# Two layers on eight cores: norm vectors with x, a place of its own for the third slab, natural slabs as pairs 512 wide, gates through Sigmoid, another slab first in layer 2

## The edit

It has five parts.

1. The norm vectors ride with x: the input `xT` has 72 more columns ahead of its 2048, the first of the two transfers takes them along, and GpSimd copies them to `gains` for the later norms. The first norm reads them where they land. Two more warming matmuls on TensorE (28 for 26).
2. The third slab has a place of its own (`third_slab`, the memory of a tile used later, `E1`), so its transfer waits for nothing and is issued behind slab 1, ahead of `x`.
3. The 16 natural slabs are 8 pairs. Each pair covers 512 output columns; its first slab holds the first half of the inner dimension, its second the other half. A slab is 2 token tiles x 4 inner tiles x 3 = 24 matmuls of 512 columns, and a pair fills two banks. Both are copied out behind the second slab. In the last pair the first bank is copied when its own token tile is done.
4. `gate_copy` of the four gate slabs evicts through Sigmoid, and the Sigmoid over all four is gone.
5. In layer 2 the slab for the compression comes first and is used as the norm's tiles come out, the small one second. The first three slabs have banks 0, 1 and 2.

```diff
@@ slabs in pairs
+        def pair_bank(s, t):
+            return 2 * (s // 2 % 2) + t
+
+        def natural_half(pe, s, src, read, tile_done=None):
+            w = weights_of(s % RING, KD // 2)
+            pe.wait_ge(split_ready, s + 1)
+            for t in range(NT):
+                if s % 2 == 0:
+                    pe.wait_ge(bank_read, read + s - BANKS + t + 1)
+                for i in range(KD // 2):
+                    k = KD // 2 * (s % 2) + i
+                    mm = three(pe, psum[:, pair_bank(s, t), :], [v[:, k, t * P:(t + 1) * P] for v in src],
+                               [v[:, i, :] for v in w], k == 0, k == KD - 1)
+                if t == 0 and tile_done is not None:
+                    mm.then_inc(tile_done, 1)
+            mm.then_inc(slab_used, 1)
...
@@ SyncE, head
-                sp.dma_start(gains[:, :, :], ins["gains"]).then_inc(first_landed[0], 16)
-                for i in range(2):
-                    sp.dma_start(xT[:, 4 * i:4 * i + 4, :], ins["xT"][:, 4 * i:4 * i + 4, :]).then_inc(first_landed[i], 16)
+                for i, part_ in enumerate((slice(0, GAINS + 4 * T), slice(GAINS + 4 * T, GAINS + KD * T))):
+                    sp.dma_start(xT_in[:, part_], ins["xT"][:, part_]).then_inc(first_landed[i], 16)
...
-                state["fed"] = 1
-                feed(sp, 0)
+                sp.dma_start(ring[:, 1, :], w_stream[1, :, :]).then_inc(slab_landed[1], 16)
+                sp.dma_start(third_slab[:, :], w_stream[2, :, :]).then_inc(first_landed[3], 16)
+                state["fed"] = 3
...
@@ GpSimd, head
+                pool.wait_ge(first_landed[0], 16)
+                pool_chain.step(pool, pool.tensor_copy(gains[:, :, :].rearrange("p g k -> p (g k)"), xT_in[:, 0:GAINS]))
...
@@ TensorE
-                keep_warm(pe, 26, 7)
+                keep_warm(pe, 28, 7)
...
-                project(pe, N_WIN_TURNED, N_WIN_NATURAL - 2, natural_slab, src_in, before=N_WIN_TURNED)
+                for s in range(N_WIN_TURNED, n_win - 2):
+                    natural_half(pe, s, src_in, state["banks"])
...
-                    project(pe, n_win - 2 + i, 1, natural_slab, src_in, before=n_win - 2 + i)
+                    natural_half(pe, n_win - 2 + i, src_in, state["banks"], qk_turned if i == 1 else None)
...
@@ ScalarE
-                split_hi(act, 2)
+                act.wait_ge(first_landed[3], 16)
+                act.wait_ge(slab_used, 1)
+                act.activation(wH[:, 0, :], third_slab[:, :], ACT.Copy).then_inc(hi_ready, 1)
+                act.sem_inc(slab_landed[0], 16)
...
-                    only_copy(act, proj, 0, s)
+                    if s % 2 == 1:
+                        for t in range(NT):
+                            if s < n_win - 1 or t == 1:
+                                act.wait_ge(slab_used, s + 1)
+                            else:
+                                act.wait_ge(qk_turned, 5)
+                            act.activation(proj[:, s - 1:s + 1, t * 256:(t + 1) * 256],
+                                           psum[:, pair_bank(s, t), :].rearrange("p (a c) -> p a c", a=2),
+                                           ACT.Copy).then_inc(bank_read, 1)
...
@@ gates, ScalarE and VectorE
-                    gate_copy(act, SIG_HG + t, GATE_BANKS[t])
+                    gate_copy(act, SIG_HG + t, GATE_BANKS[t], ACT.Sigmoid)
...
-                act.wait_ge(bank_read, gates_read + 4)
-                act.activation(gates(0), gates(0), ACT.Sigmoid).then_inc(sig_ready, 1)
...
-                dve.wait_ge(sig_ready, 2)
+                dve.wait_ge(bank_read, gates_read + 4)
...
@@ layer 2, TensorE
+                for c in range(2):
+                    out_, cols_ = psum[:, W2_BANK[SL_C], c * T:(c + 1) * T], slice(c * P, (c + 1) * P)
+                    for k in range(KD):
+                        pe.wait_ge(norm_hi, KD * last_norm.n + k + 1)
+                        for half in range(2):
+                            pe.matmul(out_, w[half][:, k, cols_], inH[:, k, :], start=(k == 0 and half == 0), stop=False)
+                    for k in range(KD):
+                        last_norm.wait_lo(pe, k | 1)
+                        mm = pe.matmul(out_, w[0][:, k, cols_], inL[:, k, :], start=False, stop=(k == KD - 1))
                 mm.then_inc(slab_used, 1)
...
+                one(SL_SMALL, small_slab)
+                last_norm.spread(pe, all_ones[:, :], last_diag, 5)
+                mix_norm.sum(pe, 6)
                 mix_norm.turn(pe, 6)
                 one(SL_SW, turned_slab)
...
@@ host: how the weights are laid out
+    def pairs(w):
+
+        return w.reshape(2, KD // 2, P, -1, 512).transpose(3, 0, 2, 1, 4).reshape(-1, P, SLAB)
```

More of the change, by code:

```diff
@@ L373, in build @@
         rawL = nc.alloc_sbuf_tensor_at("raw_lo", [P, KD, T], F32R, offset=at_gate_slab(4))
-        xT = nc.alloc_sbuf_tensor_at("xT", [P, KD, T], F32, offset=at_gate_slab(8))
+        GAINS = 9 * KD
+        xT_in = nc.alloc_sbuf_tensor_at("xT_in", [P, GAINS + KD * T], F32, offset=at_gate_slab(8))
+        xT = xT_in[:, GAINS:].rearrange("p (k t) -> p k t", t=T)
+        first_gain = lambda k: xT_in[:, k:k + 1]
         src_raw = (rawH, rawL)
@@ L602, in lo @@
                     dve.wait_ge(hi, k + 1)
-                    dve.scalar_tensor_tensor(out=dst[1][:, k, :], in0=xT[:, k, :], scalar=gains[:, 0, k:k + 1],
+                    dve.scalar_tensor_tensor(out=dst[1][:, k, :], in0=xT[:, k, :], scalar=first_gain(k),
                                              in1=dst[0][:, k, :].bitcast(F32), op0=ALU.mult, op1=ALU.subtract)\
@@ L622, in _ @@
                 split_lo(dve, 1)
-                split_lo(dve, 2)
+                dve.wait_ge(hi_ready, 3)
+                dve.tensor_tensor(wL[:, 0, :], third_slab[:, :], wH[:, 0, :].bitcast(F32), ALU.subtract)\
+                   .then_inc(split_ready, 1)
                 dve.wait_ge(rstd_ready, state["x_root"])
@@ L804, in _ @@
                 for i in (2, 3):
-                    gate_copy(act, SIG_HG + i, GATE_BANKS[i])
-                act.wait_ge(bank_read, gates_read + 4)
-                act.activation(gates(0), gates(0), ACT.Sigmoid).then_inc(sig_ready, 1)
+                    gate_copy(act, SIG_HG + i, GATE_BANKS[i], ACT.Sigmoid)
                 split_hi(act, SIG_GA + 1)
@@ L1618, in one @@
                 def one(sl, kind):
-                    project(pe, s_w2 + sl, 1, kind, src_in, before=sl, banks=W2_BANKS)
+                    pe.wait_ge(split_ready, s_w2 + sl + 1)
+                    if sl > SL_SW:
+                        pe.wait_ge(bank_read, copied_slabs(sl - 2))
+                    kind(pe, (s_w2 + sl) % RING, W2_BANK[sl], src_in).then_inc(slab_used, 1)
                 for t in range(NT):
@@ L1627, in _ @@
                 w = weights_of(s_w2 % RING, KD)
-                for k in range(KD):
-                    pe.wait_ge(norm_hi, KD * last_norm.n + k + 1)
-                    for half in range(2):
-                        pe.matmul(psum[:, s_w2 % W2_BANKS, 0:T], w[half][:, k, 0:P], inH[:, k, :],
-                                  start=(k == 0 and half == 0), stop=False)
-                for k in range(KD):
-                    last_norm.wait_lo(pe, k | 1)
-                    mm = pe.matmul(psum[:, s_w2 % W2_BANKS, 0:T], w[0][:, k, 0:P], inL[:, k, :],
-                                   start=False, stop=(k == KD - 1))
-                mm.then_inc(slab_used, 1)
-                s_c = s_w2 + SL_C
-                pe.wait_ge(split_ready, s_c + 1)
-                w = weights_of(s_c % RING, KD)
-                for c in range(2):
-                    for k in range(KD):
-                        mm = three(pe, psum[:, s_c % W2_BANKS, c * T:(c + 1) * T],
-                                   [v[:, k, c * P:(c + 1) * P] for v in w], [v[:, k, :] for v in src_in], k == 0, k == KD - 1)
-                    if c == 0:
-                        last_norm.spread(pe, all_ones[:, :], last_diag, 5)
-                        mix_norm.sum(pe, 6)
-                mm.then_inc(slab_used, 1)
+                for c in range(2):
[7 more added lines that the diff above has]
+                        mm = pe.matmul(out_, w[0][:, k, cols_], inL[:, k, :], start=False, stop=(k == KD - 1))
+                mm.then_inc(slab_used, 1)
+                one(SL_SMALL, small_slab)
+                last_norm.spread(pe, all_ones[:, :], last_diag, 5)
+                mix_norm.sum(pe, 6)
                 mix_norm.turn(pe, 6)
@@ L2454, in lay_out @@
     sec = lambda *n: np.concatenate([w_in[:, D * i:D * (i + 1)] for i in n], axis=1)
-    parts = [cols(sec(0, 1)), cols(sec(4, 5, 2, 6)), cols(sec(3, 7, 8)),
+    parts = [cols(sec(0, 1)), pairs(sec(4, 5, 2, 6)), cols(sec(3, 7, 8)),
              cols(a["w_hg_out"][0]), cols(a["w_sb_out"][0]), cols(a["w_o"][0])]
```

52 lines of the change are left out of this document (24 added, 28 removed).

## The program it belongs to

```python
h = rms_norm(x, norm1_gain)
hq, hf, hi, hg, sq, sk, sv, ga, gb = split_cols(h @ w_in, IN_SPLITS)   # nine parts, 1024 wide each
o_hg = rms_norm(hgrn2_mixer(hq, hf, hi, lower_bounds), hg_out_norm)
y_hg = (o_hg * sigmoid(hg)) @ w_hg_out
y_sb = stick_breaking(rms_norm(sq), rms_norm(sk), sv) @ w_sb_out
x = x + (sigmoid(ga) * y_hg + sigmoid(gb) * y_sb) @ w_o
x = x + (silu(gate) * up) @ w_ffn_out              # gate, up from rms_norm(x) @ w_ffn_in
# layer 2
hn = rms_norm_2(x, norm_mix)
gq, gk, gv, gr, glr, nq, kc, vc, ks, vs, kw, vw, ng = split(hn @ w_in_2)   # kc, vc go through a compression
...
```

## The kernel as it stood

| | us |
|---|---|
| median of 3 runs (lowest, highest) | 786.46 (785.55, 793.52) |
| profiled execution, own time | 788.27 |
| its span, slowest core (6) | 786.5 |
| its span, fastest core (0) | 777.7 |
| TensorE matmul busy on core 6 | 720.1 (92%) |
| VectorE busy | 465.7 (59%) |
| ScalarE busy | 333.6 (42%) |
| GpSimd busy | 85.2 (11%) |

### One profiled run, no edit

The page is one execution under the profiler, slowest core; times in us unless marked ns, Lnnn a source line. Parts: engine busy times, 40 slices in busy tenths (PEclk is TensorE's granted clock), DMA queues, the critical chain, the costliest instruction groups (busy, mean ns, idle before and its releaser), DMA issues. The chain is left out here.

```text
span 786.5 us, 13159 instructions; the slowest of 8 cores (777.7 to 786.5 us)
## 1 busy us (share of the span) xinstructions
PE 720.1 (92%) x5704; PEld 624.1 (79%) x5704; DVE 465.7 (59%) x687; ACT 333.6 (42%) x390; POOL 85.2 (11%) x122
## 2 busy tenths in 40 slices
PE   7999999999899999999999999999899898259775
PEld 7999999989888889999999999887788575123221
DVE  4575688776555647656767676455736112876443
ACT  4455566324599966354433434333446111010000
POOL 0500006001000000000000000103220001514310
PEclk8999999999999999999999999999999988555555
DMA  7655554433323345446997765557769994599995
GB/s 217 214 193 182 169 197 171 162 107 107 112 104 107 108 138 184 161 162 214 282 305 234 240 222 177 197 193 249 255 203 326 338 347 156 174 333 342 342 344 181
DMA packets 25065, 166.19 MB, mean 211 GB/s; under 512 B 3373, under 2 KB 3925, under 8 KB 5808
## 3 DMA queue, kind: packets, MB, share of 16 engines
q1 hardware_dynamic: 19392, 129.09, 49.0%
q0 software_dynamic: 5600, 36.25, 14.0%
q10 hardware_dynamic: 16, 0.01, 0.0%
HBM read 165.20 MB, written 0.14 MB: 210 GB/s over the span
## 5 line engine op out<-in xcount | busy, mean ns | idle before, releaser
L145 DVE TENSOR_TENSOR wL<-ring,wH 128x2048 fp32r<-128x2048 f32 x87 | 199.3, 2291 | 129.7 <-ACT wH L137 127.8
L137 ACT ACTIVATE wH<-ring 128x2048 fp32r<-128x2048 f32 x86 | 164.3, 1911 | 160.6 <-PE psum L151 124.2
L149 PE MATMUL psum<-inH,wH 128*128 128x256 f32 x720 | 205.9, 286 | 4.9 <-DVE wL L145 4.0
L150 PE MATMUL psum<-inL,wH 128*128 128x256 f32 x720 | 203.5, 283 | 0.0
L151 PE MATMUL psum<-inH,wL 128*128 128x256 f32 x720 | 203.5, 283 | 0.0
L149 PEld LDWEIGHTS psum<-inH,wH 128*128 128x128 f32 x720 | 137.8, 191 | 7.4 <-DVE wL L145 5.5
L150 PEld LDWEIGHTS psum<-inL,wH 128*128 128x128 f32 x720 | 137.9, 192 | 0.0
L151 PEld LDWEIGHTS psum<-inH,wL 128*128 128x128 f32 x720 | 137.8, 191 | 0.0
L149 PE MATMUL psum<-wH,inH 128*128 128x256 f32 x368 | 105.8, 288 | 0.6 <-DVE wL L145 0.4
L151 PE MATMUL psum<-wH,inL 128*128 128x256 f32 x368 | 104.6, 284 | 0.0
L150 PE MATMUL psum<-wL,inH 128*128 128x256 f32 x368 | 104.6, 284 | 0.0
(11 more groups left out here) (493 smaller groups left out, 1056.3 us busy)
## 6 DMA issues: line engine op xcount, KB each, us to landing
ring<-in_w_stream SPq DMA_DIRECT2D x87, 1024.0 KB, 4.9
own_ring<-in_w_own SPq DMA_DIRECT2D x15, 1024.0 KB, 13.8
ring<-in_w_own SPq DMA_DIRECT2D x4, 1024.0 KB, 19.2
own_late_h<-in_w_own SPq DMA_DIRECT2D x4, 1024.0 KB, 17.1
own_late_l<-in_w_own SPq DMA_DIRECT2D x3, 1024.0 KB, 13.4
w<-in_cmp_w POOLq DMA_DIRECT2D x2, 1024.0 KB, 11.4
x<-in_w_own SPq DMA_DIRECT2D x2, 1024.0 KB, 8.5
xT<-in_xT SPq DMA_DIRECT2D x2, 512.0 KB, 7.4
```

The source lines that it names most:

```text
L137: act.activation(wH[:, slot, :], ring[:, slot, :], ACT.Copy).then_inc(hi_ready, 1)
L145: dve.tensor_tensor(wL[:, slot, :], ring[:, slot, :], wH[:, slot, :].bitcast(F32), ALU.subtract).then_inc(split_ready, 1)
L149: pe.matmul(out_, lhs[0], rhs[0], start=start, stop=False)
L150: pe.matmul(out_, lhs[0], rhs[1], start=False, stop=False)
```

## A guess before measuring

TensorE, running slab after slab on slowest core 6, was taken as the bound. Terms -0.4 - 1.4 - 1.0 - 2.56 + 0.3 - 0.3 = -5.4 took 786.5 to 781.1 us; forecast's own range 778.5 to 783, wider range 776.5 to 785.5.

## Measured

The kernel now needs 0.65% less time.

| | before | after |
|---|---|---|
| median of 17 runs each, in turns on one chip (lowest), us | 788.84 (785.55) | 782.87 (780.57) |
| ratio after / before, 95% interval | | 0.9935 [0.9911, 0.9958] |
| profiled execution, own time, us | 788.27 | 781.89 |
| its span, slowest core, us | 786.5 (core 6) | 780.2 (core 2) |

The account below looks back on a forecast made before the run.

Parts of the forecast that it names:

- Vectors with x: Head: xT issued 0.44 us sooner, all on the path less 0.08 for 36 KB more; -0.4 us, bounds 0 and -0.9.
- Third slab's place: Head: third slab and x land some 10 us sooner, removing TensorE's 1.37 us wait; -1.4 us on core 6.
- Clock in the head: Head, core 6: shorter pause behind the warming matmuls keeps the granted clock higher; -1.0 us, bounds 0 and -1.9.
- Natural slabs: 16 natural slabs: 24 matmuls of 512 columns take 5.60 us a slab instead of 5.76; -2.56 us, other side -3.3.
- The wait at the keys: Natural stage: the second copy delays the queries' scaling, so TensorE waits about 0.3 us before turning keys; bounds 0 and +0.5.
- The fixed cost: Natural slabs: by the skill's 2.5 ns per warm matmul, 384 fewer give 0.96 us, not 2.56; an estimate of 782.7.
- the rival in which the columns alone count (784.5): Natural slabs: wide matmul gives nothing and a slower strided copy adds 0.8; -2.0 us in all, 784.5, chance 0.08.
- Gates: Gate stage: without the 1.91 us Sigmoid, ScalarE's copy of the next gate slab ends last; -0.3 us, bounds 0 and -0.5.
- Layer 2: First slabs of layer 2: compression slab first fills a wait but the third slab starts as now; 0, bounds -0.5 and +0.5.
- The new wait of over 1 us: Layer 2, sign of being right: TensorE waits over 1 us behind the small slab, the third slab starting as now.
- the head that gives nothing: Head: x and third slab land no earlier and the clock falls as before; -3.0 us in all, 783.5, chance 0.13.
- the good end (778.5): Whole kernel: clock stays up, issue -0.9, layer 2 gives 0.5, lower matmul pitch; -8.0 us, 778.5, chance 0.15.

Follow-up runs that it names:

- only_ride: Kernel before with only the norm vectors riding with x and 28 warming matmuls; no usable time, first matmul 12.4 us, TensorE waits from 14 to 62 us 1.6.
- only_place: Kernel before with only the third slab's own place; no usable time, first matmul 12.8 us, TensorE waits from 14 to 62 us 0.0.
- only_pairs: Kernel before with only the natural slabs paired, 512 columns wide; 782.98 us, ratio 0.9956 [0.994, 0.9972].

## Review

### Why the prediction was right or wrong

The total is near (0.65% measured, 0.7% forecast), but partly by luck, because misses of both signs cancel. On core 6, by the steps of the sum:

- *Vectors with x, -0.4*: -0.13. The step that failed is "the whole 0.44 is on the path". xT came 1.85 sooner, more than its issue moved, and then slab 0's own transfer was last. I had named what sets ScalarE's start, and not asked what is second. `only_ride` shows the same. In the mean of the cores the first matmul did not move, so the -0.13 itself is within what the cores vary by.
- *Third slab's place, -1.4*: -1.4, and W is 0 on all cores (`only_place`). Over the 32 cores of kernels without this part it was 2.1 in the mean, so core 6 had less than the usual to win.
- *Clock in the head, -1.0*: -1.1. From the first matmul to the first natural slab core 6 takes 50.15 before (62.73 - 12.58) and 47.63 after, 1.4 of the difference the wait. That this term was met is in part luck of the core: without the waits the eight cores take 48.3 in the mean before and 47.8 after, and the clock falls in the head on seven of the eight both times.
- *Natural slabs, -2.56, with +0.3 for the pairs*: -3.25 together. The size of the first was off: 5.53 a slab, not 5.60, which is 3.7 for 16. I took the row of the same operation from another stage, though the row of this stage tells more: 256 columns cost 0.120 and 512 cost 0.2267, so 256 more columns cost 106.7 ns, which is one each cycle at 2.4 GHz, and 13.3 ns of either matmul are left over. Of the 11.06 us of a pair 10.88 are 48 steps of 0.2267; most of the other 0.18 stands where a new pair begins. The wait at the keys was 0.57 and not 0.3, another of 0.2 stands ahead of the second pair. These give 3.7 - 0.6 - 0.2 = 2.9; the last 0.3 to the 3.25 was not followed up.
- *The fixed cost*: `only_pairs` shows 3.25 for the pairs, so the rival in which the columns alone count (784.5) falls. The Trainium skill, "TensorE: Matmul & The Clock Gate", section "Wait — 56ns, not 53.3ns?", gives about 2.5 ns for a warm matmul, by which the pairs would have won an estimated 0.96. The trace does not agree: it shows 13.3 ns and 3.25 us.
- *Gates, -0.3*: -0.8 on core 6, -0.7 in the mean. The chain was right (0.27 sooner). Left out was that the way out of the block is shorter when ScalarE meets last (0.44) than when VectorE does (0.91 to 0.95).
- *Layer 2, 0*: +2.7 on core 6, +1.0 in the mean of the cores. The new wait of over 1 us came as forecast, and the low part of the third slab starts 11.8 behind the selection, where it started 11.5. What failed is the conclusion that the same start means the same time: one pause of 2.54 became two of 1.69 and 1.15 with four short matmuls between them, and behind these the clock fell. The clock had a term in the head and none here, though behind the old pause it fell on six of the eight cores already. The size on core 6 is the extreme one: before it was one of two cores that kept the clock, after one of three that lost it for longest.
- *The rest* is no part of the change: C is 1.4 longer on core 6, within what it varies by, and the stages behind D are 3.8 shorter there, since in the profiled execution of before cores 6 and 7 alone stood at a clock of 0.81 from about 620 us.

The sum of the steps is -0.13 - 1.4 - 1.1 - 3.25 - 0.8 + 2.7 = -4.0 on core 6, and with the rest -6.4. In the mean over the cores of the two profiled executions it is -5.9 (A; -6.4 against the mean of 148.2), -0.7 (B) and +1.0 (D), together -5.6; C is 0.7 longer and the stages behind D 0.7 shorter. That is the 5.6 by which the spans fell in the mean, and the 5.1 of the medians within their interval (3.3 to 7.0). Of the rivals, the head that gives nothing falls with W = 0, and the good end (778.5) with the clock, which did not stay up on all cores, and with the issue, which gave nothing.

### What to carry to other kernels

A wait that changes its shape may cost more even where its end stays: look at what the clock did on each core behind the old pause, and give the new one its own term. If a chain over several engines (sum, mean, root, diagonal) hangs on a small matmul, try that matmul ahead of the block that does not need it; here this, with one copy on VectorE moved back, took 3.9 us off one stage. When a transfer is moved forward, ask which landing is second. And check a term that fits on one core against the mean of all of them.

### What had not been expected of the hardware

- A matmul of 256 columns costs 0.120 us and one of 512 0.2267, both 13.3 ns more than their columns at the 0.417 ns that the difference gives for each; in the feed-forward output 512 cost 0.2333, also with the loops turned.
- A 1 MB transfer on SyncE's queue took 9.1 to 12.9 us to land while GpSimd's queue moved 2 MB at the same time, and 4.8 to 5.6 when these were issued later.
- With the same two waits of 1.7 and 1.3 us one core's clock fell to 0.50 and its neighbour's stayed at 1.00, which makes 2.6 us over the stage. Behind a single wait of 2.5 us the clock fell on 24 of 32 cores.
- The start of the next block came 0.91 to 0.95 us behind the last engine when that was VectorE and 0.44 when it was ScalarE.
